# Moving all stick-breaking scores and scans of a hybrid attention step into the second half of its value projection

### Which function is being tuned?

```
z = einsum('bqhd,bkhd->bhqk', q, k) * 64 ** -0.5
log_keep = where(k_pos < q_pos, log_sigmoid(-z), 0)
after = cumsum(log_keep, reverse=True) - log_keep
a = where(k_pos < q_pos, exp(log_sigmoid(z) + after), 0)
o = einsum('bhqk,bkhd->bqhd', a, v)
```

### What was edited?

All eight stick-breaking heads now have their rooms in `kT` (head minus 4 gives the tile), the buffer `z` is gone, and all eight are scored and scanned within the second half. `score(6)` moves from tile `h = 7` to `h = 6`, and `score(7)`, which stood in the tail, to `h = 7`. Turns of differential weights move from steps 2 and 4 to steps 3 and 5, and the sample's three small steps stand behind a turn or a score. In the tail, turned groups use four banks (0 to 3) and results two pairs of banks (6, 7 and 4, 5); the copy of the differential results and a small copy move from ACT to DVE, behind the scans. Key places for feed-forward weights come free head by head, and the order of the places changes accordingly.

```diff
@@ scalar engine, second half
-                if h == 1:
-                    collect_sample()
                 if 1 <= h <= HEADS_D:
                     collect(2 * h - 2)
+                    if h == 1:
+                        collect_sample()
                     collect(2 * h - 1)
...
-                if HEADS_D <= h < HEADS_D + 2:
+                if HEADS_D <= h < 2 * HEADS_D:
                     keep(2 * h - HEADS_D)
                     keep(2 * h - HEADS_D + 1)
@@ vector engine, second half
-            nc.vector.memset(kT[:, 0:HEADS_D, s["seq"]:s["seq"] + 1], 1.0).then_inc(t["zeroed"], 1)
+            nc.vector.memset(kT[:, :, s["seq"]:s["seq"] + 1], 1.0).then_inc(t["zeroed"], 1)
...
-            for h in range(HEADS_D):
+            for h in range(HEADS_S):
                 x, seq = stick_room(HEADS_D + h), s["seq"]
                 dve.wait_ge(t["kept"], h + 1)
@@ tensor engine, between(n, k)
                 if (h, k) == (0, 3):
                     score(0)
-                if (h, k) == (1, 1):
+                if 1 <= h <= HEADS_D and k == 3:
+                    turn(2 * h - 2)
+                if (h, k) == (1, 3):
                     finish_sample()
-                if (h, k) == (2, 0):
+                if (h, k) == (2, 3):
                     join_sample()
-                if (h, k) == (2, 3):
+                if 1 <= h <= HEADS_D and k == 5:
+                    turn(2 * h - 1)
+                if 1 <= h <= HEADS_D + 1 and k == 5 or HEADS_D + 2 <= h < 2 * HEADS_D and k == 3:
+                    score(h)
+                if (h, k) == (2, 5):
                     sum_sample()
-                if 1 <= h <= HEADS_D and k == 2:
-                    turn(2 * h - 2)
-                if 1 <= h <= HEADS_D and k == 4:
-                    turn(2 * h - 1)
-                if 1 <= h <= HEADS_D + 1 and k == 5:
-                    score(h)
-                if (h, k) == (HEADS_D + 3, 3):
-                    score(HEADS_D + 2)
@@ places and banks of the tail
-        early_k = list(range(K_FIRST, K_FIRST + EARLY))
-        late_k = list(range(K_FIRST + EARLY, V_LAST))
-        cycle = [A_FIRST, A_FIRST + 1, A_NEAR] + list(range(V_DIFF, V_STICK)) + late_k[1:] + [late_k[0]] + early_k
-        cycle += [A_STICK] + list(range(V_STICK, C_FIRST)) + [V_LAST]
+        k_places = list(range(K_FIRST, V_LAST))
+        cycle = [A_FIRST, A_FIRST + 1, A_NEAR] + list(range(V_DIFF, V_STICK)) + [A_STICK] + k_places
+        cycle += list(range(V_STICK, C_FIRST)) + [V_LAST]
...
-            return 6 + (head % 2 if head != HEADS_D - 1 else 0)
+            return (6 if head % 4 < 2 else 4) + head % 2
+
+        def out_bank(j):
+
+            return (6, 7, 4, 5)[j % 4]
...
-            return z[:, head - 2 * HEADS_D] if head >= 2 * HEADS_D else kT[:, head - HEADS_D]
+            return kT[:, head - HEADS_D]
@@ vector engine, tail
             dve.wait_ge(t["v_done"], NV)
-            nc.vector.memset(z[:, :, SEQ:SEQ + 1], 1.0).then_inc(z_ends, 1)
+            dve.wait_ge(o_turned, 1)
+            nc.vector.tensor_scalar(mixed[:, 0:HEADS_D, 0:OWN], ps[:, 7].rearrange("p (h n) -> p h n", n=P), sub, None,
+                                    ALU.mult).then_inc(d_rows_out, 1)
...
-            for head in range(2 * HEADS_D, NH):
-                x, h = stick_room(head), head - HEADS_D
...
@@ tensor engine, tail
                 for G in (2 * head, 2 * head + 1):
-                    pe.wait_ge(a_copied, G - 1)
+                    if G >= 2 * HEADS_D + 4:
+                        pe.wait_ge(a_copied, G - 3)
...
-                pe.wait_ge(o_read, head)
+                if head < HEADS_D + 4:
+                    pe.wait_ge(*((d_rows_out, 1) if head == HEADS_D else (t["v_read"], NV)))
+                else:
+                    pe.wait_ge(o_read, head - 2)
...
+            pe.wait_ge(t["kept"], HEADS_S)
+            for head in (4, 5, 6):
+                turn(head)
             pe.wait_ge(t["v_read"], NV)
-            pe.wait_ge(a_copied, 2 * HEADS_D)
-            turn(4)
-            turn(5)
-            pe.wait_ge(d_rows_out, 1)
-            turn(6)
-            score(10)
             values_s(4)
             turn(7)
             turn(8)
             values_s(6)
-            turn(9)
-            turn(10)
+            for head in (9, 10, 11):
+                turn(head)
             values_s(8)
-            turn(11)
             values_s(10)
```

More of the change, by code:

```diff
@@ L1068, in attend_and_feed @@
     assert ROWS_D == CHUNK and HEADS_S * OWN_S == CHUNK
[L1069 to L1082, removed]
+    AT = 8
     groups = [(head, list(range(a, a + 4))) for head in range(NH) for a in range(0, SEQ // P, 4)]
@@ L1139, in attend_and_feed @@
         yT = t["xg_own"]
[L1141 to L1144, removed]
+        unit_used, mixed_done, d_rows_out = sem("unit_used"), sem("mixed_done"), sem("d_rows_out")
+        far_done, biased, scanned, ready = (t[n] for n in ("far_done", "biased", "scanned", "ready"))
         a_turned, a_copied, a_used, o_done, o_read = (t[n] for n in ("a_turned", "a_copied", "a_used", "o_done", "o_read"))
@@ L1232, in o_bank, with last_head_of @@
         def o_bank(head):
-            return 6 + (head % 2 if head != HEADS_D - 1 else 0)
-        def scores_of(n):
-            return ps[:, 2 * side(n):2 * side(n) + 2].rearrange("p b n -> p (b n)")
+            return (6 if head % 4 < 2 else 4) + head % 2
+        def out_bank(j):
+            return (6, 7, 4, 5)[j % 4]
         def stick_room(head):
-            return z[:, head - 2 * HEADS_D] if head >= 2 * HEADS_D else kT[:, head - HEADS_D]
[L1243 to L1265, removed]
+            return kT[:, head - HEADS_D]
+        def last_head_of(place):
+            last_word = (place - K_FIRST + 1) * UNIT - 1
+            return HEADS_D + min(last_word // T, KD - 1)
         @block.sync
@@ L1324, in _ @@
         def _(act):
[L1325 to L1328, removed]
             def collect(G):
@@ L1347, in _ @@
             act.wait_ge(t["v_done"], NV)
[L1348 to L1359 removed]
+            for head in (4, 5, 6):
+                collect_head(head)
             result(4)
@@ L1365, in _ @@
             result(7)
-            collect_head(9)
-            collect_head(10)
-            result(8)
-            result(9)
-            collect_head(11)
-            result(10)
-            result(11)
+            for head in (9, 10, 11):
+                collect_head(head)
+            for head in (8, 9, 10, 11):
+                result(head)
             def high_part(i):
@@ L1570, in _ @@
         def _(pe):
-            def item_freed_if_any(n):
-                if n is not None:
-                    item_freed(pe, n)
-            def score(head):
-                n, u = item_of[head, 0], key_tile(head)
-                item_freed_if_any(side_user[n])
-                item_freed_if_any(side_user[n + 1])
-                for b in range(SEQ // BANK):
-                    for m in range(2):
-                        rows = map_rows(m)
-                        last = nc.tensor.matmul(scores_of(n + m)[:, b * BANK:(b + 1) * BANK], q_all[rows, u],
-                                                kT[rows, u, b * BANK:(b + 1) * BANK], start=True, stop=True)
-                        if b == SEQ // BANK - 1:
-                            last.then_inc(scored, 1)
             def turn(head):
@@ L1666, in _ @@
                         pe.wait_ge(o_read, HEADS_D + 2 * (k - HEADS_D + 1))
-                    last = nc.tensor.matmul(ps[:, 4 + j % 4, 0:TOK], unit(U_OUT + j)[:, k], mixed[:, k], start=(k == 0),
+                    last = nc.tensor.matmul(ps[:, out_bank(j), 0:TOK], unit(U_OUT + j)[:, k], mixed[:, k], start=(k == 0),
                                             stop=(k == KD - 1))
```

40 lines of the change are left out of this document (10 added, 30 removed).

### Where does the old version spend its time?

One profiled execution on the slowest core, in us unless ns is written; L12 is line 12 of the kernel. 1 busy time (PEld: TensorE's weight loads), 2 busy tenths in 40 slices (PEclk: granted clock), 3 DMA queues, 4 the chain that ended last, 5 costly groups with the idle time before them and its releaser, 6 DMA issues. The chain is left out here.

```text
span 448.6 us, 7505 instructions; the slowest of 8 cores (442.0 to 448.6 us)
## 1 busy us (share of the span) xinstructions
PE 424.0 (95%) x3073; PEld 364.1 (81%) x3073; DVE 243.2 (54%) x428; ACT 191.6 (43%) x316; POOL 52.9 (12%) x65
## 2 busy tenths in 40 slices
PE   5989999999999999999989999889989999999993
PEld 4889999998888777665666667668989999997992
DVE  2465853451332700007423339092767999999994
ACT  3595002020111400045424443275847777776761
POOL 0000030000000100000023000100012544543000
PEclk9989989999999999999989999999879899999997
DMA  6972083456778416432000070199999998884001
GB/s 145 323 264 94 7 341 126 145 175 209 234 234 271 143 40 241 177 107 94 2 0 1 7 273 1 10 338 303 334 309 313 325 309 303 290 298 135 1 2 50
DMA packets 26914, 78.21 MB, mean 174 GB/s; under 512 B 2944, under 2 KB 5888, under 8 KB 26752
## 3 DMA queue, kind: packets, MB, share of 16 engines
q1 hardware_dynamic: 26432, 76.16, 51.8%
q0 software_dynamic: 448, 1.57, 1.0%
HBM read 75.59 MB, written 2.13 MB: 173 GB/s over the span
## 5 line engine op out<-in xcount | busy, mean ns | idle before, releaser
L757 PE MATMUL ps<-xg_hi,w_hi 128*128 128x364 f32 (+1 forms) x192 | 67.6, 352 | 6.6 <-DVE w_lo L517 3.4
L758 PE MATMUL ps<-xg_lo,w_hi 128*128 128x364 f32 (+1 forms) x192 | 65.0, 338 | 0.0
L1029 PE MATMUL ps<-w_hi,xg_hi 128*128 128x512 f32 (+1 forms) x144 | 60.4, 419 | 0.0
L1650 PE MATMUL ps<-hg,ff_hi 128*128 128x272 f32 x352 | 57.9, 308 | 1.3 <-DVE hg L1480 1.2
L1031 PE MATMUL ps<-w_hi,xg_lo 128*128 128x512 f32 (+1 forms) x144 | 57.0, 396 | 0.0
L1030 PE MATMUL ps<-w_lo,xg_hi 128*128 128x512 f32 (+1 forms) x144 | 56.8, 394 | 0.0
L1650 PEld LDWEIGHTS ps<-hg,ff_hi 128*128 128x128 f32 x352 | 49.0, 199 | 1.8 <-DVE hg L1480 1.4
L512 DVE TENSOR_TENSOR w_lo<-ring_a,w_hi 128x1024 fp32r<-128x1024 f32 (+1 forms) x16 | 18.7, 1171 | 53.2 <-ACT w_hi L325 53.0
L757 PEld LDWEIGHTS ps<-xg_hi,w_hi 128*128 128x128 f32 x192 | 37.9, 198 | 11.7 <-issue 5.8
L760 PE MATMUL ps<-xg_hi,w_lo 128*128 128x364 f32 (+1 forms) x192 | 43.4, 336 | 0.0
L758 PEld LDWEIGHTS ps<-xg_lo,w_hi 128*128 128x128 f32 x192 | 37.9, 198 | 0.0
(11 more groups left out here) (179 smaller groups left out, 637.8 us busy)
## 6 DMA issues: line engine op xcount, KB each, us to landing
v<-in_w_gu SPq DMA_DIRECT2D x18, 512.0 KB, 7.9
v<-in_k_cache SPq DMA_DIRECT2D x16, 512.0 KB, 5.0
v<-in_v_cache SPq DMA_DIRECT2D x16, 512.0 KB, 5.3
kT<-in_w_gu SPq DMA_DIRECT2D x16, 512.0 KB, 9.6
ring_a<-in_w_kv SPq DMA_DIRECT2D x14, 512.0 KB, 4.5
ring_a<-in_w_gu SPq DMA_DIRECT2D x10, 512.0 KB, 6.3
v<-in_w_q SPq DMA_DIRECT2D x8, 512.0 KB, 4.2
v<-in_x_t SPq DMA_DIRECT2D x7, 544.0 KB, 13.3
```

Of the source, the lines that this page charges most:

```text
L757: nc.tensor.matmul(out, w[0], xg_hi[:, k, a:a + n], start=(k == 0), stop=False)
L758: nc.tensor.matmul(out, w[0], xg_lo[:, k, a:a + n], start=False, stop=False)
L1029: nc.tensor.matmul(out, x[0], w[0], start=(k == 0), stop=False)
L1650: nc.tensor.matmul(ps[:, bank, 0:2 * TOK], w[:, e], x[:, e], start=(begins and e == 0), stop=False)
```

### What were the times without the change?

| what | us |
|---|---|
| median of 3 runs (lowest, highest) | 451.5 (451.2, 452.79) |
| the profiled execution's own time | 450.37 |
| its slowest core's span (core 7) | 448.6 |
| spans of the other cores | 442.0 to 447.2 |
| PE busy on core 7 | 424.0 (95%) |
| DVE, ACT busy on core 7 | 243.2 (54%), 191.6 (43%) |

### What did the forecast say?

PE, busy for 95% of core 7's span, was taken to bound the kernel. Gains of 1.3 (to the values' end) and 5.3 (tail) made 6.6: 450.37 to 443.8 profiled, median 1.1 above, so 445 us, range 442.5 to 449.2.

### What happened to the run time?

Faster: a run takes 1.3% less time than it did.

The changed kernel takes 446.8 us (median of four runs, 445.3 to 447.9); beside it the kernel before took 452.1 (median of four). The ratio is 0.9874, 95% interval 0.9844 to 0.9904: 1.3% faster. The forecast was 445, with a range of 442.5 to 449.2.

What follows compares the result with a forecast made beforehand.

Steps and rivals of the forecast that it cites:

- up to the end of the values: Second half on core 7: waits and low clock gain 3.7, scores cost 2.1 and 0.2; values end 1.3 us earlier.
- Core 7 did not stay slowest: Whole span: core 7 goes from 448.6 to 442.0 us, core 2 to 441.4, so core 7 stays slowest.
- Waits of the second half: PE's waits in the second half of the values: 1.3 us after, 3.1 before, a gain of 1.8.
- the forecast 0.75: First turn, tile h = 1: PE arrives about 214.9, weights come about 215.65, a wait of 0.75 us instead of 0.51.
- The added score: Second half: one more score of 1.99 us plus 0.1 edge, and 0.1 of waiting each at score(6) and score(7).
- The low clock behind the join: Second half, tile h = 2: half clock goes with the join's 1.37 wait, saving 1.9 us, bounds 0 and 1.9.
- Tail: Last value matmul to output projection: 16.5 us against 21.8, bounds 15.9 to 19.9, with a 0.45 wait at values_s(4).
- Loads and everything behind the tail at nothing: Output projection and feed-forward loads: no cost, slack of 21 us becomes 16; rival that loads eat the gain, 450, chance 0.05.
- The denser tail: Rival: the tail without gaps falls to 0.81 clock, 16.5 us become 20.4, time 449; chance 0.14.
- The half clock behind the new waits: Rival: waits of 0.75 (first turn) or 0.45 (tail) bring half clock, 1.9 to 3.8 us, time 447 to 449; chance 0.10.
- DVE's eight scans: Rival, slower: DVE carries all scans before the copy values_s(4) awaits and could lag one tile, 9 us, time 454; chance 0.06.

Runs made afterwards that it cites:

- e12: The changed kernel unaltered, run once more beside the kernel before on the same chip; ratio to before 0.984 (0.979 to 0.989).
- e8: The changed kernel unaltered, on another chip; values 79.6 us in two cores, 81.2 in six, tail 15.8 in all; no ratio.
- e1: The kernel before with only the new order of turns, finish, join and sum in the second half; ratio to before 0.986 (0.981 to 0.990).
- e2: The changed kernel with the old order of turns, finish, join and sum in the second half; ratio to before 0.980 (0.974 to 0.987).
- e3: The changed kernel with the tail's old banks: turned groups in two, results in one pair, old output projection order; ratio to before 0.984 (0.980 to 0.988).
- e6: The changed kernel with each of the join's two groups of four narrow matmuls issued twice; 443.7 us in a single run.
- e9: The changed kernel with the old second-half order and only the last matmul of each join group issued; values 82.2 us, clean core 80.7.

### Why was the prediction right, and where it missed?

On core 7 the prediction took 6.6 us off the span; 5.8 came off (448.6 to 442.8): 0.26 instead of 1.3 up to the end of the values (81.42 to 81.16), 5.95 instead of 5.3 in the tail; the first score came 0.36 later and the rest took 0.05 longer. That these last two are small is luck: between the two profiled executions the time ahead of the first score moved from 6.0 us earlier (core 2) to 4.8 later (core 4) in single cores. And the tail's 0.65 too much hides more than half of the 1.04 too little ahead of it. Core 7 did not stay slowest: core 4 gained 6.1 us in the two stages and still took 443.5, 442.8 before.

*Waits of the second half*: 1.3 forecast, 0.94 measured (0.71 and 0.23; the two scores and the join none). The order alone is worth 2.36 where 1.8 was forecast; 2.1 of it are waits, the rest is open. The 0.71 comes close to the forecast 0.75 because two errors cancel: without its 0.51 of waiting PE was at `finish_sample` at 213.70, and two steps of 0.69 more make 215.08, not 214.9; the turn started 8.35 behind the first score, as before, which is 215.78 and not 215.65.

*The added score*: 2.1 and 0.2 forecast, 2.15 measured.

*The low clock behind the join* is the step that failed. The prediction took it away with the join's wait: "With it I take the low clock away". The wait in its old place was one of two causes, as the short join behind it shows; the 2.17 us of 8-column matmuls are the other, and they stayed. Without the wait 31 of 56 cores still fall, among them the two slowest of the profiled execution, 4 and 7. A fall is 1.6 us, where the prediction had 1.9; the profiled execution came out 1.5 above its forecast of 443.8 and the median 1.8 above 445, which is of that size, though other terms moved too. The Trainium skill, "TensorE: Matmul & The Clock Gate", section "HAM oscillation — how this bites in real kernels", puts the half clock of its kernel down to the engine's waits for DMA between groups of matmuls. Those waits were longer than the 1.35 us here, and the run with the wait and the short join goes the same way (7 of 8 cores); the doubled join shows the same fall with no wait at all (8 of 8).

*Tail*: 16.5 forecast, 15.8 measured. The last subtraction ended 2.95 behind the values (2.9 forecast) and the copy took 0.74 (0.68) and was done 3.6 behind (3.75). The turns of three heads in one piece took 2.78, not 3.3, so PE stood 0.93 at `values_s(4)` instead of 0.45; the rest took 12.1 instead of 12.75, 0.5 of that for the same reason. So the tail lies just below the forecast's lower bound of 15.9, though that bound held no wait. The run with the old banks shows how the tail's gain is made up: 3.5 of it are the banks, which the prediction did not separate from the sigmoids that leave ACT.

*Loads and everything behind the tail at nothing*: no transfer is waited for. Core 7 took the same 138.0 there, but at a different clock (0.93 before, 0.89 after), so the equality is no measure. The mean over the cores went from 135.8 to 136.8, but the same changed kernel had 134.4 in e12: how much of this part runs at 0.81 differs from run to run. Cores 4 to 7 spent 58 to 61 us of it at 0.81 here and 11 to 21 before, cores 0 to 3 16 to 17 and 30 to 45 before; in e12 there is none, in e8 127 to 132 in six cores. With one trace of each it is not shown whether the change has a part in it.

*Rivals.* The denser tail did not lose clock: 1.00 in core 4, and 15.8 us in all 64 cores of eight runs. In the first runs the 0.81 begins in the output projection, 4.7 us into it on core 4 and 6.0 on core 7 of before. The Trainium skill's 13/16 for a die with three busy cores ("TensorE: Matmul & The Clock Gate", section "Seeing it yourself") agrees with the 0.81 of that projection; the tail at 1.00 does not follow from it, nor do e1, e2, e3, e6 and e9 to e12, in whose traces no core shows 0.81 anywhere. Core 4 of e12, in the output projection:

```profile
312.00:316.00 4.00, 4.00 (x37) 4.00 (x36) 4.00 (x9) 4.00 (x9) 0.00 (x0) 1.00 1.01 372
```

The half clock behind the new waits did not come: 0.71 and 0.93 are followed by full clock in every core. DVE's eight scans stayed 3 us behind the values, not a tile.

In the first runs the mean span of the eight cores fell by more than the slowest: from 445.3 to 438.6 in the two profiled executions, 6.7, and the time by 5.1. On the chip of e12 the mean span fell from 442.3 to 435.0, 7.3, where the stages give 7.6 against the trace of before, and the time by about as much (a ratio of 0.984 is 7 us). The timed core is the slowest of eight, each with low clock of its own, and the change cannot promise that it meets less.

### What carries over to other kernels?

When low clock follows a wait, look at what the engine does right behind the wait: narrow matmuls there may bring the low clock without it, and it takes a look at every core to see it. Moving work out of a tail pays through what it frees: the scans moved at no gain of their own, and the emptied PSUM banks gave 3.5 us. When an engine takes over a small copy that another waits for, place the copy ahead of its last long operation whose result is needed later.

### What did the runs show of the hardware?

- Half clock came behind 2.17 us of 8-column matmuls without any idle time in 31 of 56 cores, behind 4.27 us of them in 8 of 8, behind two runs of 1.05 a step apart in 4 of 16, behind 0.83 in none of 8; each fall cost 1.6 us. Behind a wait of 1.35 to 1.37 and 0.8 us of them it came in 7 of 8.
- 2.78 us of 128-column transposes with 0.93 of waiting behind them were followed by full clock in all 64 cores of eight runs. In the old tail, with waits of 0.78, 1.08 and 0.82 in a row between short turns, 5 of 16 cores (before and e1) fell once and took 23.4 us instead of 21.8.
- Eight transposes of one head read 1.06 to 1.09 us between waits; 24 in one piece read 2.78, which is 0.93 a head.
- The same kernel's rest behind the tail took 134.6 to 138.3 us a core in its first profiled execution, 133.3 to 136.4 in e12 and 134.9 to 146.0 in e8. Its output projection ran at 1.00 in all eight cores in e12 and fell to 0.81 in all eight in the first; 64 cores of eight runs on two chips show no 0.81 at all.
